# An output projection begun inside the attention that feeds it

## The chip, the cores and the metric

One core of one Trainium2 chip runs the whole program as a single launch, in float32. The time is the device time of that core in microseconds (us); several executions are made and their median is given. One more execution is taken by the hardware profiler, which gives the span and all rows below.

## The reference, cut to what matters

The model is a two-layer encoder over 1024 tokens of width 1024. Each layer has a mixer, a cross attention over a memory of 256 rows, and a mixture of 32 experts. The change touches the cross attention and what is added behind it:

```python
def cross_attention(h, memn, wq, wkv, wo):
    q = (h @ wq).reshape(B, S, X_HEADS, X_HD)             # 4 heads of 128
    kv = (memn @ wkv).reshape(B, M, 2, X_HEADS, X_HD)
    s = jnp.einsum('bqhd,bkhd->bhqk', q, kv[:, :, 0]).astype(F32) * (X_HD ** -0.5)
    p = jax.nn.softmax(s, axis=-1)
    o = jnp.einsum('bhqk,bkhd->bqhd', p.astype(kv.dtype), kv[:, :, 1]).reshape(B, S, X_W)
    return o @ wo                                         # (1024 x 512) @ (512 x 1024)

    # in the layer
    h = rmsnorm(x, c_norm[i])
    x = x + cross_attention(h, memn, c_wq[i], c_wkv[i], c_wo[i])
    h = rmsnorm(x, f_norm[i])
    x = x + hier_moe(h, ...)
```

## The kernel before, in words

The program is a sequence of phases. Each phase has its own semaphores. At its end all engines meet in a barrier, SyncE clears the phase's semaphores (14 for the cross attention), and all engines meet again before the next phase's first instruction. So a phase ends for everybody when its last engine is done. Tokens are in eight blocks of 128. PSUM has eight banks of 512 floats; `m.bank(b, n)` is bank b, and a read of 1024 columns covers two neighbouring banks.

The phase `cross_attention` goes over four heads. TensorE runs `project(h)` (queries for all tokens into banks 0 and 1, keys into bank 6, values into bank 7), `scores(h)` (eight blocks of 128 x 256 scores into banks 2 to 5) and `outputs(h)`. In the loop, `project(h + 1)` and `scores(h + 1)` stand ahead of `outputs(h)`, so TensorE has the next head's work while the softmax of head h runs. The last head has no next one.

The softmax of a head is a chain: VectorE takes the row maxima of banks 2 to 5 (L1861), ScalarE makes eight exponentials (L1829), VectorE takes the reciprocal (L1865) and scales all eight blocks (L1868). `outputs(h)` then turns the 16 tiles with TensorE (L1792) into banks 0, 1 and 6, 7, ScalarE copies them to SBUF in two instructions (L1842), TensorE makes the head's output in eight products into banks 0 and 1 (L1798), and ScalarE copies it into the head's columns at `MT0` (L1844, semaphore `mixed`). On ScalarE the eight exponentials of head h + 1 are queued behind this copy of head h.

SyncE's queue loads the heads' weights two heads ahead and then, at its end, the four chunks of the output weights `c_wo` (`ahead(sp)`, L168, semaphores `cout0` and `cout1`).

The next phase, `project_add`, multiplies what is in `MT0` with `c_wo` and adds it to x. Chunk c of the contraction is head c. For the first four token blocks the products are ordered by chunk and then by block, into the eight banks (block b has banks 2b and 2b + 1); each of them is two products of 128x512 (L222). VectorE adds a block to x when its last chunk is done (L308, semaphore `summed`), and blocks 4 to 7 wait for a bank pair that an add has freed. Behind the products come the row norm, the turned rows for the router (L235), the router's logits (L248) and their turn (L256). SyncE issues at the head of this phase the gain (L200), the router's weights (L204, L206) and the three weights of the first expert (L1899, `load_first_expert`), then the stores of the normalised rows (L213). `project_add` is used four times; the two behind the cross attentions are called `cout0` and `cout1`. The phase `mixture` with the routing and the experts follows.

Of the kernel before, what the change touches and what calls it, by code (L numbers as in the profile page):

```python
# [24 lines left out]
ACT = mybir.ActivationFunctionType  # L25
# [142 lines left out]
            eng.dma_start(m.a(at[c], D, p0, p1), rows).then_inc(sem, 16)  # L168


def project_add(nc, m, name, w, ww, buf, gain, ahead=None, reload=None, h_dram=None, router=None):

# [10 lines left out]
    with Phase(nc, name) as ph:  # L185
# [5 lines left out]
        with ph.block() as block:  # L191
# [26 lines left out]
            @block.tensor  # L218
            def _(pe):
                def product(c, blk):  # L220
                    for h in range(2):
                        t = nc.tensor.matmul(m.bank(2 * (blk % 4) + h), m.a(MT0 + c * S + blk * P, P),  # L222
                                             m.a(ww[c] + h * BANK, BANK),
                                             start=(c == 0), stop=(c == nfc - 1))
                    if c == nfc - 1:
                        t.then_inc(summed, 1)

                def turn(blk):

                    pe.wait_ge(h_ready, blk + 1)  # L230
                    pe.wait_ge(added, 5 + blk % 2)
                    if blk >= 2:
                        pe.wait_ge(copied, blk - 1)
                    for c in range(KC):
                        t = nc.tensor.transpose(m.bank(2 * (blk % 2), P, at=c * P),  # L235
                                                m.a(h0 + (blk % 2) * D + c * P, P), m.ident())
                    t.then_inc(turned, 1)

                def logits(g):
                    u, z = GROUPS[g]  # L240
                    if g == 0:
                        pe.wait_ge(wr_in, 32 * len(router))
                        pe.wait_ge(added, NB)
                    if g >= 2:
                        pe.wait_ge(lt_ok, g - 1)
                    pe.wait_ge(copied, z)
                    for c in range(KC):
                        t = nc.tensor.matmul(m.bank(4 + 2 * (g % 2), (z - u) * P, p1=NR),  # L248
                                             m.a(wr0 + c * NR, NR), m.a(HT0 + c * S + u * P, (z - u) * P),
                                             start=(c == 0), stop=(c == KC - 1))  # L250
                    t.then_inc(lg_ok, 1)

                def turn_logits(g):
                    pe.wait_ge(lt_ok, g + 1)
                    for u in range(*GROUPS[g]):
                        nc.tensor.transpose(m.bank(ROUTE_BANK, NR, at=u * NR), m.a(lt0 + u * P, P, p1=NR),  # L256
                                            m.ident(NR))

                for c in range(nfc):
                    pe.wait_ge(w_in[c], 16 * len(w(c)))  # L260
                    for blk in range(4):
                        product(c, blk)
                for blk in range(4, NB):
                    pe.wait_ge(added, blk - 3)
                    for c in range(nfc):
                        product(c, blk)
                    if blk >= 6:
                        turn(blk - 6)
                for blk in range(2, NB):
                    turn(blk)  # L270
                    if router is not None and blk in (4, 6):
                        logits(blk // 2 - 2)
                    if router is not None and blk in (5, 7):
                        turn_logits(blk // 2 - 2)
                if router is not None:
                    logits(2)
                    turn_logits(2)
# [1432 lines left out]
        .then_inc(m.ahead[f"cross{layer}"][3 * (h % 2) + t], 16)  # L1710


def cross_attention(nc, m, d, layer, ahead):

    w0 = W0
    q0 = w0 + 6 * KC * P
# [7 lines left out]
    with Phase(nc, f"cross{layer}") as ph:  # L1724
# [4 lines left out]
        with ph.block() as block:  # L1729
# [9 lines left out]
            def _(pe):  # L1739
# [31 lines left out]
                def scores(h):  # L1771
                    s = h % 2
                    pe.wait_ge(q_ok, h + 1)
                    pe.wait_ge(kv_ok, 2 * h + 1)
                    if h >= 1:
                        pe.wait_ge(exped, h)
                    for u in range(NB):
                        x = nc.tensor.matmul(m.bank(2 + u // 2, M_LEN, at=(u % 2) * M_LEN),
                                             m.a(q0 + s * S + u * P, P), m.a(k0 + s * M_LEN, M_LEN),
                                             start=True, stop=True)  # L1780
                    x.then_inc(scored, 1)

                def outputs(h):
                    s = h % 2
                    pe.wait_ge(p_ok, h + 1)
                    pe.wait_ge(kv_ok, 2 * min(h + 2, XH))
                    pe.wait_ge(q_ok, min(h + 2, XH))
                    if h >= 1:
                        pe.wait_ge(mixed, h)
                    for b in range(2):  # L1790
                        for u in range(NB):
                            x = nc.tensor.transpose(m.bank(6 * b, P, at=u * P),  # L1792
                                                    m.a(e0 + (s * NB + u) * M_LEN + b * P, P), m.ident())
                        x.then_inc(p_turned, 1)
                    pe.wait_ge(pt_ok, 2 * h + 2)
                    for half in range(2):
                        for b in range(2):
                            x = nc.tensor.matmul(m.bank(half), m.a(v0 + s * M_LEN + b * P, P),  # L1798
                                                 m.a(pt0 + b * S + half * BANK, BANK),
                                                 start=(b == 0), stop=(b == 1))  # L1800
                    x.then_inc(pv, 1)
# [3 lines left out]
                for h in range(XH):  # L1805
                    if h + 1 < XH:
                        project(h + 1)
                        scores(h + 1)
                    outputs(h)

            @block.scalar
            def _(act):
                def copies(h):
                    s = h % 2
                    act.wait_ge(qp, h + 1)
                    nc.scalar.activation(m.a(q0 + s * S, S), m.bank(0, S), ACT.Copy).then_inc(q_ok, 1)
                    act.wait_ge(kp, h + 1)
                    nc.scalar.activation(m.a(k0 + s * M_LEN, M_LEN), m.bank(6, M_LEN),
                                         ACT.Copy).then_inc(kv_ok, 1)
                    act.wait_ge(vp, h + 1)  # L1820
                    nc.scalar.activation(m.a(v0 + s * M_LEN, M_LEN), m.bank(7, M_LEN),
                                         ACT.Copy).then_inc(kv_ok, 1)

                def exps(h):
                    s = h % 2
                    c = sm0 + 24 * s
                    act.wait_ge(neg_ok, h + 1)
                    for u in range(NB):
                        x = nc.scalar.activation(m.a(e0 + (s * NB + u) * M_LEN, M_LEN),  # L1829
                                                 m.bank(2 + u // 2, M_LEN, at=(u % 2) * M_LEN), ACT.Exp,  # L1830
                                                 bias=m.a(c + 8 + u, 1), scale=SCALE,
                                                 accum_out=m.a(c + 16 + u, 1))
                    x.then_inc(exped, 1)

                copies(0)
                exps(0)
                for h in range(XH):
                    if h + 1 < XH:
                        copies(h + 1)
                    for b in range(2):  # L1840
                        act.wait_ge(p_turned, 2 * h + b + 1)
                        nc.scalar.activation(m.a(pt0 + b * S, S), m.bank(6 * b, S), ACT.Copy).then_inc(pt_ok, 1)  # L1842
                    act.wait_ge(pv, h + 1)
                    nc.scalar.activation(m.a(MT0 + h * S, S), m.bank(0, S), ACT.Copy).then_inc(mixed, 1)  # L1844
                    if h + 1 < XH:
                        exps(h + 1)

# [725 lines left out]
def program(nc, d, out, stop=None):  # L2573
# [38 lines left out]
    for layer in range(2):  # L2612
        if layer == 1:
# [3 lines left out]
            ]  # L2617
        steps += [
            lambda L=layer: cross_attention(nc, m, d, L, lambda eng: load_chunks(
                m, eng, f"cout{L}", rows(d["c_wo"][L]), CO_W)),  # L2620
            lambda L=layer: project_add(nc, m, f"cout{L}", rows(d["c_wo"][L]), CO_W, CO_BUF, d["f_norm"][L],
                                        ahead=lambda eng: load_first_expert(m, eng, d, L), h_dram=h_dram,
                                        router=((d["f_w_grp"][L], d["f_b_grp"][L], 0, NG),
                                                (d["f_w_exp"][L], d["f_b_exp"][L], NG, NR))),
            lambda L=layer: mixture(nc, m, d, L, table, h_dram, y_dram,
# [65 lines left out]
```

## Time and profile before

| | |
|---|---|
| median of 3 runs | 3264.79 us (3262.13 to 3264.84) |
| the profiled execution's own time | 3264.69 us |
| its span from the first to the last instruction | 3263.1 us |
| TensorE matmul busy | 2927.6 us, 90% of the span |
| VectorE, ScalarE, GpSimd busy | 862.2, 708.8, 198.3 us |
| mean granted TensorE clock | 0.950 of full |

Times in the rows are in us from the start of the span. PE is TensorE with its matmuls, PEld its weight loads, DVE VectorE, ACT ScalarE, SP SyncE; a q behind the name is the engine's sequencer, which issues transfers and waits. L222 is line 222 of the kernel before. A matmul's end is modelled by the profiler. The granted clock is 1.00 when TensorE has its full 2.4 GHz and 0.50 at 1.2 GHz; a mean between the two is a stretch with some of each.

### The profile page before, as it was taken

Reading aid. Unit: us, or ns where it says so; the run is one execution under the profiler, and the core shown is the slowest. Engines: PE = TensorE matmul, PEld = TensorE weight load, DVE = VectorE, ACT = ScalarE, POOL = GpSimd, SP = SyncE. Lnnn points to the kernel's source line nnn. Section 1 sums busy time; section 2 is a strip of 40 time slices with the busy share of each in tenths; the row PEclk is TensorE's granted clock in tenths of the full one; section 3 lists DMA queues with packets and bytes.
Section 4 is the critical chain, followed back from the end, with each engine's and each line's share of the span. In section 5 each row is a group of like instructions: output and inputs, shape, how many; then the busy total and the mean of one; then the engine's idle time right before and its main releaser. Section 6 shows DMA issues by size and latency. Waiting matters only on the chain. (4 is left out here: it accounts for less than half of the span.)

```text
span 3263.1 us, 29975 instructions
## 1 busy us (share of the span) xinstructions
PE 2927.6 (90%) x10794; PEld 1530.4 (47%) x10794; DVE 862.2 (26%) x1743; ACT 708.8 (22%) x1346; POOL 198.3 (6%) x253
## 2 busy tenths in 40 slices
PE   6989998989999896999999689998998869999993
PEld 4844554546545543444444345445455434444441
DVE  4433344655511123000000216244121230000004
ACT  2124444010002221111111214233122201111112
POOL 0030000000000002000000200000000020000002
PEclk8999999999999997999999889999999979999997
DMA  5181020111311034899999910012020259999996
GB/s 158 78 346 43 13 71 14 51 52 39 131 30 50 15 131 154 349 410 405 406 410 402 321 45 14 1 39 59 0 65 18 122 182 390 403 401 411 402 409 265
DMA packets 166407, 596.01 MB, mean 183 GB/s; under 512 B 41480, under 2 KB 103816, under 8 KB 139306
## 3 DMA queue, kind: packets, MB, share of 16 engines
q1 hardware_dynamic: 132218, 484.02, 39.3%
q0 software_dynamic: 22656, 75.55, 6.1%
q10 hardware_dynamic: 11440, 35.20, 2.8%
q8 instruction: 58, 0.95, 0.1%
q14 instruction: 35, 0.29, 0.0%
HBM read 523.36 MB, written 71.37 MB: 182 GB/s over the span
## 5 line engine op out<-in xcount | busy, mean ns | idle before, releaser
L2261 PE MATMUL psum<-sbuf 128*128 128x512 f32 x1024 | 453.4, 601 | 3.4 <-ACT sbuf L2377 2.2
L222 PE MATMUL psum<-sbuf 128*128 128x512 f32 x768 | 334.4, 597 | 11.3 <-PEq L153 11.3
L2261 PEld LDWEIGHTS psum<-sbuf 128*128 128x128 f32 x1024 | 194.1, 192 | 239.2 <-issue 234.3
L222 PEld LDWEIGHTS psum<-sbuf 128*128 128x128 f32 x768 | 146.6, 192 | 195.2 <-issue 195.2
L2303 PE MATMUL psum<-sbuf 128*128 128x512 f32 x512 | 230.0, 603 | 1.4 <-ACT sbuf L2391 1.4
L2273 PE MATMUL psum<-sbuf 128*64 128x512 f32 x512 | 226.6, 595 | 2.2 <-ACT sbuf L2377 2.2
L2275 PE MATMUL psum<-sbuf 128*64 128x512 f32 x512 | 226.6, 596 | 0.0
L2449 DVE TENSOR_TENSOR sbuf<-sbuf,psum 128x512 f32<-128x512 f32 x32 | 22.0, 688 | 620.0 <-PE psum L2261 618.4
L1479 PE MATMUL psum<-sbuf 128*128 128x512 f32 x384 | 170.7, 606 | 9.0 <-issue 9.0
L843 PE MATMUL psum<-sbuf 128*128 128x512 f32 x384 | 170.7, 605 | 6.9 <-DVE sbuf L1063 3.7
L1180 PE MATMUL psum<-sbuf 128*128 128x512 f32 x384 | 169.2, 600 | 6.0 <-PEq L153 6.0
L2303 PEld LDWEIGHTS psum<-sbuf 128*128 128x128 f32 x512 | 96.6, 194 | 113.6 <-issue 111.5
L2453 DVE TENSOR_TENSOR sbuf<-sbuf,psum 64x512 f32<-64x512 f32 x32 | 22.1, 691 | 416.2 <-ACT sbuf L2386 416.2
L2273 PEld LDWEIGHTS psum<-sbuf 128*64 128x64 f32 x512 | 67.5, 137 | 134.0 <-issue 127.9
L1753 PE MATMUL psum<-sbuf 128*128 128x512 f32 x256 | 115.0, 609 | 10.9 <-PEq L153 6.1
L1479 PEld LDWEIGHTS psum<-sbuf 128*128 128x128 f32 x384 | 74.2, 195 | 102.5 <-issue 102.5
L308 DVE TENSOR_TENSOR sbuf<-psum,sbuf 128x1024 f32<-128x1024 f32 x32 | 39.2, 1225 | 312.1 <-PE psum L222 312.1
L2315 PE MATMUL psum<-sbuf 128*64 128x512 f32 x512 | 118.6, 606 | 3.1 <-ACT sbuf L2391 3.1
L843 PEld LDWEIGHTS psum<-sbuf 128*128 128x128 f32 x384 | 74.0, 194 | 100.3 <-issue 93.0
L1354 DVE CUSTOM_DVE_ANT_0 sbuf<-sbuf,psum 128x1024 f32<-128x1024 f32 x64 | 78.2, 1221 | 160.3 <-PE psum L1195 159.6
L1180 PEld LDWEIGHTS psum<-sbuf 128*128 128x128 f32 x384 | 72.9, 192 | 97.2 <-issue 97.2
L2377 ACT ACTIVATE sbuf<-psum 128x1024 f32<-128x1024 f32 x64 | 51.9, 810 | 270.8 <-PE psum L2250 269.9
(323 smaller groups left out, 3537.8 us busy)
## 6 DMA issues: line engine op xcount, KB each, us to landing
sbuf<-in_f_w_gate SPq DMA_DIRECT2D x64, 2048.0 KB, 13.5
sbuf<-in_f_w_up SPq DMA_DIRECT2D x64, 2048.0 KB, 18.1
sbuf<-in_f_w_down SPq DMA_DIRECT2D x64, 2048.0 KB, 18.1
y_slots<-sbuf POOLq DMA_DIRECT2D x48, 512.0 KB, 19.9
y_slots<-sbuf ACTq DMA_DIRECT2D x32, 512.0 KB, 11.6
sbuf<-in_e_w_in SPq DMA_DIRECT2D x24, 512.0 KB, 3.9
sbuf<-in_x SPq DMA_DIRECT2D x2, 4096.0 KB, 15.5
spectra<-sbuf ACTq DMA_DIRECT2D x8, 1024.0 KB, 3.9
```

What stands on the lines that cost most here:

```text
L222: t = nc.tensor.matmul(m.bank(2 * (blk % 4) + h), m.a(MT0 + c * S + blk * P, P), m.a(ww[c] + h * BANK, BANK), start=(c == 0), stop=(c == n ...
L843: y = nc.tensor.matmul(m.bank(4 * s + h), m.a(HYW0 + (n % 2 * KC + c) * P, P), m.a(HT0 + c * S + h * BANK, BANK), start=(c == 0), stop=(c ...
L1180: x = nc.tensor.matmul(m.bank(bank + h), m.a(w0 + (t * KC + c) * P, P), m.a(HT0 + c * S + h * BANK, BANK), start=(c == 0), stop=(c == KC - 1))
L1354: nc.vector.tensor_tensor_reduce(m.a(e_at[u % 3] + s * S, S), m.a(mh0 + (NB - 1 - u) * P, S), m.bank(2 * s, S), 1.0, -3.0e38, ALU.add, ALU ...
L1479: x = nc.tensor.matmul(m.bank(b + h), m.a(w0 + (t * KC + c) * P, P), m.a(HT0 + c * S + h * BANK, BANK), start=(c == 0), stop=(c == KC - 1))
L1753: x = nc.tensor.matmul(m.bank(b), m.a(w(0, c), P), m.a(HT0 + c * S + b * BANK, BANK), start=(c == 0), stop=(c == KC - 1))
L2261: x = nc.tensor.matmul(m.bank(b), m.a(xt0 + c * P, P), m.a(wat[0][t] + c * EH, EH), start=(c == 0), stop=(c == KC - 1))
L2273: g = nc.tensor.matmul(m.bank(7, p1=SMALL), xt, m.a(wat[1][0] + c * EH, EH), start=(c == 0), stop=(c == KC - 1))
L2275: u = nc.tensor.matmul(m.bank(7, p0=SMALL), xt, m.a(wat[1][1] + c * EH, EH), start=(c == 0), stop=(c == KC - 1))
L2303: x = nc.tensor.matmul(m.bank(5 + h), m.a(ht0 + c * P, P), m.a(wat[0][2] + c * D + h * BANK, BANK), start=(c == 0), stop=(c == HC - 1))
L2315: x = nc.tensor.matmul(m.bank(5, p0=h * SMALL, p1=(h + 1) * SMALL), ht, m.a(wat[1][2] + c * D + h * BANK, BANK), start=(c == 0), stop=(c = ...
L2377: nc.scalar.activation(m.a(xt0 + s * D, w), m.bank(0, w), ACT.Copy).then_inc(xt_ok, 1)
```

## The change

Three of the four heads are already there while the last head's softmax runs. In both cross attentions TensorE now makes the products of chunks 0 to 2 for two token blocks within the attention's phase: those of block 3 (into banks 6 and 7) ahead of the last head's `outputs`, those of block 0 (into banks 0 and 1) behind it. For this the last head's transposes go to banks 0 to 3 in place of 0, 1, 6, 7, and its output to banks 4 and 5 in place of 0 and 1. The PSUM contents stay over the barrier. In `project_add` blocks 0 and 3 then get only their last chunk, with the accumulation going on; blocks 1 and 2 get all four, and the order of the rest is as it was.

```diff
-def project_add(nc, m, name, w, ww, buf, gain, ahead=None, reload=None, h_dram=None, router=None):
+def project_add(nc, m, name, w, ww, buf, gain, ahead=None, reload=None, h_dram=None, router=None,
+                begun=()):
...
                 for c in range(nfc):
                     pe.wait_ge(w_in[c], 16 * len(w(c)))
                     for blk in range(4):
-                        product(c, blk)
+                        if blk not in begun or c == nfc - 1:
+                            product(c, blk)
...
-def cross_attention(nc, m, d, layer, ahead):
+def cross_attention(nc, m, d, layer, ahead, wo_name):
...
+                def out_product(blk):
+
+                    for c in range(XH - 1):
+                        pe.wait_ge(m.ahead[wo_name][c], 16)
+                        pe.wait_ge(mixed, c + 1)
+                        for half in range(2):
+                            nc.tensor.matmul(m.bank(2 * blk + half), m.a(MT0 + c * S + blk * P, P),
+                                             m.a(CO_W[c] + half * BANK, BANK), start=(c == 0), stop=False)
+
                 def outputs(h):
                     s = h % 2
+                    turn_bank, out_bank = ((0, 2), 4) if h == XH - 1 else ((0, 6), 0)
...
-                            x = nc.tensor.transpose(m.bank(6 * b, P, at=u * P),
+                            x = nc.tensor.transpose(m.bank(turn_bank[b], P, at=u * P),
...
-                            x = nc.tensor.matmul(m.bank(half), m.a(v0 + s * M_LEN + b * P, P),
+                            x = nc.tensor.matmul(m.bank(out_bank + half), m.a(v0 + s * M_LEN + b * P, P),
...
+                    if h == XH - 1:
+                        out_product(3)
                     outputs(h)
+                out_product(0)
...
-                        nc.scalar.activation(m.a(pt0 + b * S, S), m.bank(6 * b, S), ACT.Copy).then_inc(pt_ok, 1)
+                        nc.scalar.activation(m.a(pt0 + b * S, S), m.bank(turn_bank[b], S), ACT.Copy).then_inc(pt_ok, 1)
                     act.wait_ge(pv, h + 1)
-                    nc.scalar.activation(m.a(MT0 + h * S, S), m.bank(0, S), ACT.Copy).then_inc(mixed, 1)
+                    nc.scalar.activation(m.a(MT0 + h * S, S), m.bank(out_bank, S), ACT.Copy).then_inc(mixed, 1)
...
-                m, eng, f"cout{L}", rows(d["c_wo"][L]), CO_W)),
+                m, eng, f"cout{L}", rows(d["c_wo"][L]), CO_W), f"cout{L}"),
...
-                                        ahead=lambda eng: load_first_expert(m, eng, d, L), h_dram=h_dram,
+                                        ahead=lambda eng: load_first_expert(m, eng, d, L), h_dram=h_dram, begun=(0, 3),
```

## Rows read from the trace of the kernel before

**Rows 1.** The page: busy time of each engine, its share, its instructions.

```profile
PE 2927.6 (90%) x10794; PEld 1530.4 (47%) x10794; DVE 862.2 (26%) x1743; ACT 708.8 (22%) x1346; POOL 198.3 (6%) x253
```

**Rows 2.** Busy time by stage: stretch, its length, engines, granted clock, transfers' share, GB/s.

```profile
1172.00:1236.00 64.00, 58.05 (x196) 28.57 (x194) 20.39 (x20) 20.09 (x30) 0.00 (x0) 0.95 0.16 66
1300.00:1840.00 540.00, 536.72 (x1858) 233.59 (x1858) 21.38 (x31) 83.70 (x124) 46.42 (x60) 1.00 0.98 390
...
2671.00:3216.00 545.00, 539.51 (x1871) 234.51 (x1869) 21.38 (x31) 84.30 (x125) 47.45 (x61) 1.00 0.95 383
```

**Rows 3.** Timeline, layer 0, last head: start, length, instruction, count, [idle before, what ended it].

```profile
1122.71 1.91 PE L1792 MATMUL psum<-sbuf 128*128 128x128 f32 x16
1125.78 3.70 PE L1798 MATMUL psum<-sbuf 128*128 128x512 f32 x8 [1.15 <-ACT sbuf L1842]
...
1129.52 1.02 ACT L1844 ACTIVATE sbuf<-psum 128x1024 f32<-128x1024 f32 x1 [3.79 <-PE psum L1798]
...
1136.80 3.67 PE L1792 MATMUL psum<-sbuf 128*128 128x128 f32 x16 [7.32 <-DVE sbuf L1868]
...
1141.59 5.39 PE L1798 MATMUL psum<-sbuf 128*128 128x512 f32 x8 [1.11 <-ACT sbuf L1842]
...
1143.46 0.34 PEld L1798 LDWEIGHTS psum<-sbuf 128*128 128x128 f32 x1 [0.52 <-issue]
1144.31 0.34 PEld L1798 LDWEIGHTS psum<-sbuf 128*128 128x128 f32 x1 [0.52 <-issue]
...
1147.01 1.02 ACT L1844 ACTIVATE sbuf<-psum 128x1024 f32<-128x1024 f32 x1 [5.48 <-PE psum L1798]
...
1149.39 23.84 PE L222 MATMUL psum<-sbuf 128*128 128x512 f32 x55 [2.41 <-PEq L153]
```

**Rows 4.** Timeline of TensorE, layer 1, the same place.

```profile
2508.32 3.67 PE L1792 MATMUL psum<-sbuf 128*128 128x128 f32 x16 [7.33 <-DVE sbuf L1868]
2513.11 5.70 PE L1798 MATMUL psum<-sbuf 128*128 128x512 f32 x8 [1.11 <-ACT sbuf L1842]
2521.20 24.27 PE L222 MATMUL psum<-sbuf 128*128 128x512 f32 x56 [2.39 <-PEq L153]
```

**Rows 5.** By stage: from the last head's transposes to its output, both layers.

```profile
1136.80:1147.00 10.20, 9.06 (x24) 5.36 (x24) 0.00 (x0) 2.05 (x2) 0.00 (x0) 0.60 0.00 0
...
2508.30:2518.80 10.50, 9.37 (x24) 5.50 (x24) 0.00 (x0) 2.05 (x2) 0.00 (x0) 0.58 0.00 0
```

**Rows 6.** By stage, the first products of six phases; timeline of two of these starts.

```profile
879.10:882.50 3.40, 3.36 (x5) 1.56 (x6) 0.00 (x0) 0.00 (x0) 0.00 (x0) 0.55 0.58 216
...
2379.50:2384.10 4.60, 4.59 (x7) 2.01 (x8) 0.00 (x0) 0.00 (x0) 0.00 (x0) 0.63 0.00 0
1149.40:1153.00 3.60, 3.60 (x9) 1.69 (x10) 0.00 (x0) 0.00 (x0) 0.00 (x0) 1.00 0.72 159
2521.20:2525.00 3.80, 3.80 (x9) 1.79 (x10) 0.00 (x0) 0.00 (x0) 0.00 (x0) 1.00 0.72 167
...
879.14 11.19 PE L222 MATMUL psum<-sbuf 128*128 128x512 f32 x22 [3.56 <-PEq L153]
...
2250.11 8.37 PE L222 MATMUL psum<-sbuf 128*128 128x512 f32 x15 [2.92 <-PEq L153]
```

**Rows 7.** Issues of the output weights: timeline of layer 0; time to landing, both layers.

```profile
1055.34 2.14 SPq L168 DMA_DIRECT2D sbuf<-in_c_wo  x4
...
DMA to landing us min/median/max: 5.1/6.9/8.1
```

**Rows 8.** Timeline, layer 0: the end of `project_add` and the first issue behind it.

```profile
1235.18 0.31 PE L256 MATMUL psum<-sbuf 36*128 36x36 f32 x2 [0.47 <-ACT sbuf L324]
...
1236.86 0.33 SPq L1948 DMA_DIRECT2D sbuf<-in_c_iota  x1
```

**Rows 9.** First expert's weights by line: lengths of the issues, first and last start; landing.

```profile
L1899 SPq DMA_DIRECT2D sbuf<-in_f_w_down x2: 431/432/432, 1154.0 to 2525.9; - x2
...
DMA to landing us min/median/max: 8.1/12.6/17.0
```

More of the change, by code:

```diff
@@ L1837, in _ @@
                 for h in range(XH):
+                    turn_bank, out_bank = ((0, 2), 4) if h == XH - 1 else ((0, 6), 0)
                     if h + 1 < XH:
```

## The prediction

> **What bounds the kernel now.** I read the page first. TensorE is busy for 2927.6 of 3263.1 us [rows 1], so what I have to find is TensorE time that is lost, and then whether work saved at two places far from the end still reaches the end. Second, busy time by stage: in the two long expert stretches TensorE has 536.72 of 540.00 us and 539.51 of 545.00 us of matmuls [rows 2]; the reader should see that TensorE sets the pace there, and that the transfers, though 98% and 95% busy, are not waited for. Between a cross attention and the experts, from 1172 to 1236, TensorE again has 58.05 of 64.00 us while transfers fall to a share of 0.16 [rows 2]: the weight transfers have come to rest there. So what is gained before that point shifts everything behind it.
>
> Third, the timeline around the last head of the first cross attention [rows 3]. TensorE finishes head 2's output at 1125.78 + 3.70 = 1129.48 and starts head 3's transposes at 1136.80: 7.32 us idle, ended by VectorE's scaling of the exponentials (L1868). ScalarE copies head 2's output first (1129.52 to 1130.54), then come eight exponentials, the reciprocal and the scaling. That is one dependent chain, and nothing in the change shortens it. The second layer shows 7.33 us [rows 4].
>
> Fourth, the clock. Before the gap 16 transposes take 1.91 us, after it 3.67 us; the eight output matmuls take 3.70 us before and 5.39 us after, with weight loads 1144.31 - 1143.46 = 0.85 us apart in the slow part [rows 3], where the fast pitch is 0.43. The granted clock is 0.60 on average from 1136.8 to 1147.0 and 0.58 in layer 1 [rows 5], a mixture of the levels 1.2 and 2.4 GHz. It is back at full before the projection: 1.00 there [rows 6].
>
> Last, the end of the phase. The last copy of ScalarE ends at 1147.01 + 1.02 = 1148.03, the projection's first product starts at 1149.39 [rows 3]: 1.36 us of barriers and semaphore clearing, which begins when the last engine is done. TensorE itself was done at 1146.98 and sits idle for 2.41 us.
>
> **The change, part by part.** The pitch of a 128x512 product at full clock: the first 55 products of the projection take 23.84 us in layer 0, the first 56 take 24.27 us in layer 1 [rows 3, 4], so one more product is 0.43 us (23.84 / 55 is 0.433, with the last one's tail in it).
>
> Removed: for blocks 0 and 3 the projection skips chunks 0 to 2, that is 2 blocks x 3 chunks x 2 halves = 12 products, 12 x 0.43 = 5.16 us a layer. They stood on the path: TensorE runs them back to back at the head of the phase, and VectorE's adds wait for the last chunk, whose order is unchanged. The tail of the phase keeps its pattern and comes 5.16 us sooner after the phase's start.
>
> Added, block 3: six products ahead of head 3's transposes, 6 x 0.43 = 2.58 us. They need heads 0 to 2, and the last of these copies ends at 1130.54. The first four products run until 1129.48 + 4 x 0.43 = 1131.20, so the fifth doesn't wait either, and the block ends at 1132.06. The transposes can't start before 1136.80. Cost: nothing, hidden by the 7.32 us gap, of which 4.74 us stay idle; without that cover it would cost 2.58 us. Behind these products stand the transposes, for which ScalarE's copies and the barrier wait, so a late weight would cost in full. The weights are issued by 1055.34 + 2.14 = 1057.48 and land within 8.1 us [rows 7]: some 64 us early. The new banks change no size: the copies read as many columns as before, and banks 4 and 5 were last read by the exponentials, which are over. Between a waste of 0.1 us and a gain of 0.1 us I take nothing for banks and added waits; all these waits are on things long done.
>
> Added, block 0: six products after head 3's output, 2.58 us. ScalarE's last copy runs beside them (1.02 us), so the last engine to finish is now TensorE, at 1146.98 + 2.58 = 1149.56 in place of 1148.03: 1.53 us later. Does the barrier cost more when TensorE is last? In the next phase it is last: it ends at 1235.18 + 0.31 = 1235.49 and SyncE's first issue is at 1236.86 [rows 8], 1.37 us, the same as 1.36. So the phase starts 1.53 us later, and with it the issues on SyncE's queue of gain, router weights and first expert. These have time: the first expert is issued by 1154.0 and lands within 17.0 us [rows 9], and is used behind the barrier at 1236.
>
> Sum at an unchanged clock: 1.53 - 5.16 = -3.63 us a layer. The second layer gives the same with its idle 2.39 us [rows 4], -3.64. Together -7.27.
>
> The clock is the unknown cost. Two places. First, the gap before the transposes shrinks from 7.32 to 4.74 us. Lower bound: the clock stays full; transposes and output would then take (1125.78 - 1122.71) + 3.70 = 6.77 us as for head 2, in place of 1146.98 - 1136.80 = 10.18 and 2518.81 - 2508.32 = 10.49 [rows 3, 4]: -3.41 and -3.72. Upper bound: it falls later and returns later, and all eight output products and the six new ones go at 0.855: 8 x 0.855 = 6.84 in place of 5.39 and 5.70 (+1.45, +1.14), and 6 x 0.855 - 2.58 = +2.55 each. The nearest rows are the idle times ahead of the other phases: after 3.56 and after 2.92 us the first products run at half clock, and so they do at all four such starts with idle times in between [rows 6]. 4.74 us is more than any of these, so I take it that the clock falls all the same, and returns under the output products as it does now. The term is zero.
>
> The Trainium skill has a rule for this place (TensorE: Matmul & The Clock Gate, section "Why this matters for your kernels"): idle gaps between bursts of matmuls are to be kept short, as the clock goes back to half in a long one. It goes with my zero; only if the shortened gap were short in its sense would the sum be -14.4.
>
> Second, the projection's start. At the four starts named, the loss is the length times the missing clock: 3.40 x 0.45 = 1.53 us at the first, 4.60 x 0.37 = 1.70 at the last [rows 6]. Ahead of the projections changed here the idle time is 2.41 us and the clock stayed at 1.00 [rows 3, 6], so close under 2.92 that I doubt it stays in every execution. After the change this idle time is some 1.4 us, further from harm. I count half of one such loss, 0.8 us, as an average gain (0 to 3.3 as bounds).
>
> Total: 3264.69 - 7.27 - 0.8 = 3256.6. That is against the profiled execution's own 3264.69; the median of the runs is 3264.79, so both stand for one state, and I say 3256.5. A change within 0.2% (6.5 us) can hardly be told from none here.
>
> **The rivals.**
> *The clock survives the shortened gap.* -7.27 - 3.41 - 3.72 gives 3250.3. For it: the products fill a third of the gap. Against: every idle time from 2.92 us up in [rows 6] is followed by half clock.
>
> *The half clock lasts longer* (on the other side). The clock falls later in the gap, and so returns later: in the projection in place of the output products. Per layer 3.63 - 1.45 - 2.55 leaves -0.37, so a loss of 0.37, and 0.05 in layer 1; with the projection's first products at half too (1.53 to 1.70) +2.0 and +1.7. That is 3265.1 to 3268.4. It decides once some 8.5 products more than now (3.63 / 0.425) run at half in a layer. For it: an idle stretch and short transposes come just ahead. Against: the clock came back within the output products in both layers, and the busy stretch is now longer. A half of it, in one layer, would leave about 3261.
>
> *The experts are paced by transfers, from the first expert's issue on.* That issue comes 1.53 us later, so 3264.69 + 2 x 1.53 = 3267.7, slower. For it: a share of 0.98 at 390 GB/s. It decides if the queue never rests between that issue and the end. Against: it rests at 0.16 from 1172 to 1236, and TensorE has no gaps in the expert stretches [rows 2]. The Trainium skill (Perfetto Trace Analysis, section "Roofline") puts the ceiling of a single core's 16 DMA engines at about 435 GB/s. By that, an estimate, the weights of 32 experts (three of 1024 x 512 floats each, 201 MB) would need 463 us of the 540, so the transfers would have slack, as the trace says.
>
> **How the numbers follow.** The sum as worked out: 0.78 (0.70 of it faster by over 0.2%, 0.08 within, where a half clock takes back a little). The clock survives: 0.07, faster. The half clock lasts longer: 0.11 (0.09 within, 0.02 slower). Paced by transfers: 0.04 (0.03 within, 0.01 slower). So faster 0.77, same 0.20, slower 0.03. The range reaches down to the surviving clock, 3250.5, and up to 3260.5, where one layer has lost most of its gain; above lie most of the last two rivals, about 0.13, below some 0.03.
>
> **What would show it.** In the changed profile: six products right behind head 2's output, an idle time before the transposes of about 4.7 us still ended by VectorE's scaling; transposes of some 3.7 us (half clock) rather than 1.9; six products behind head 3's output with the copy under them; 1.36 us from their end to the projection; 100 products in place of 112 (seven blocks of 16) ahead of the first turn of the normalised rows; and the expert stretches as long as before. The prediction fails if the products of block 3 wait for anything, if the clock is at half when the projection starts, or if the experts' stretch grows by what was saved.

## The result, and the profile after

The changed kernel takes 3244.76 us (median of 4 runs, 3243.65 to 3245.48) against 3264.36 for the kernel before; the ratio is 0.9943, 95% interval 0.9930 to 0.9955. That is 19.6 us less by the medians. By the ratio it is 18.6 us (15 to 23); in the experiments below, the microseconds beside a ratio are the ratio times the median of the kernel before, measured with it. The forecast was 3256.5 with a range of 3250.5 to 3260.5, so the direction was right and the size was not: the gain is 2.4 times what was forecast.

The timeline of TensorE in layer 0 of the changed kernel, in the columns of [rows 3]:

```profile
1129.14 3.70 PE L1810 MATMUL psum<-sbuf 128*128 128x512 f32 x8 [1.15 <-ACT sbuf L1858]
1132.67 5.31 PE L1791 MATMUL psum<-sbuf 128*128 128x512 f32 x12
1140.16 1.97 PE L1804 MATMUL psum<-sbuf 128*128 128x128 f32 x16 [2.17 <-DVE sbuf L1884]
1143.28 3.70 PE L1810 MATMUL psum<-sbuf 128*128 128x512 f32 x8 [1.15 <-ACT sbuf L1858]
1146.82 5.31 PE L1791 MATMUL psum<-sbuf 128*128 128x512 f32 x12
1153.47 21.70 PE L223 MATMUL psum<-sbuf 128*128 128x512 f32 x50 [1.34 <-PEq L153]
```

L1791 is `out_product`. A record is one instruction in the trace; the x in a row counts records. The code makes six products in each call, and each call has left twelve records and taken 5.31 us, where the prediction had six records and 2.58. So the idle time before the transposes is 2.17 us, not 4.74. The transposes take 1.97 us and the output products 3.70 us: both at full clock, against 3.67 and 5.39 in [rows 3]. The stretches by stage show the same in the column of the granted clock (the one ahead of the last two), for the gap, for transposes and output, and for the start of the projection:

```profile
1132.84:1140.16 7.32, 5.15 (x13) 1.94 (x12) 2.49 (x2) 4.67 (x17) 0.00 (x0) 1.00 0.00 0
1140.16:1146.98 6.82, 5.67 (x25) 3.52 (x26) 0.00 (x0) 1.94 (x2) 0.00 (x0) 1.00 0.00 0
1153.50:1157.10 3.60, 3.60 (x9) 1.69 (x10) 0.00 (x0) 0.00 (x0) 0.00 (x0) 1.00 0.66 154
```

1.00 in the second row stands against 0.60 in [rows 5]. Layer 1, the counterpart of [rows 4]:

```profile
2494.13 5.31 PE L1791 MATMUL psum<-sbuf 128*128 128x512 f32 x12
2501.61 1.97 PE L1804 MATMUL psum<-sbuf 128*128 128x128 f32 x16 [2.17 <-DVE sbuf L1884]
2504.73 3.70 PE L1810 MATMUL psum<-sbuf 128*128 128x512 f32 x8 [1.16 <-ACT sbuf L1858]
```

The timeline of all engines has the projection ahead of the first turn in one row, and, further on, the end of that phase and the first issue behind it, the counterpart of [rows 8]:

```profile
1153.47 38.01 PE L223 MATMUL psum<-sbuf 128*128 128x512 f32 x88 [1.34 <-PEq L153]
```

```profile
1228.82 0.31 PE L257 MATMUL psum<-sbuf 36*128 36x36 f32 x2 [0.47 <-ACT sbuf L326]
...
1230.50 0.33 SPq L1964 DMA_DIRECT2D sbuf<-in_c_iota  x1
```

These are 88 records, not the 100 expected. From the projection's first product to that issue it is 1230.50 - 1153.47 = 77.03 us, against 1236.86 - 1149.39 = 87.47 before [rows 3, 8]: 10.44 us less, not 5.16.

### The profile page after: what moved, and what is told of

It reads as the page before. It is cut to its first block and busy times, and to the rows that moved or that the text cites. A ratio compares the mean times of both kernels' runs of the same rounds, so it can differ in the third digit from the quotient of the medians.

```text
span 3243.9 us, 29987 instructions
## 1 busy us (share of the span) xinstructions
PE 2920.7 (90%) x10794; PEld 1528.6 (47%) x10794; DVE 862.5 (27%) x1743; ACT 708.5 (22%) x1346; POOL 200.0 (6%) x253
## 5 line engine op out<-in xcount | busy, mean ns | idle before, releaser
L2277 PE MATMUL psum<-sbuf 128*128 128x512 f32 x1024 | 452.8, 601 | 2.4 <-ACT sbuf L2393 2.2
L223 PE MATMUL psum<-sbuf 128*128 128x512 f32 x720 | 314.0, 598 | 9.1 <-PEq L153 9.1
L2277 PEld LDWEIGHTS psum<-sbuf 128*128 128x128 f32 x1024 | 194.1, 192 | 237.5 <-issue 232.5
L2319 PE MATMUL psum<-sbuf 128*128 128x512 f32 x512 | 227.6, 598 | 1.4 <-ACT sbuf L2407 1.4
L223 PEld LDWEIGHTS psum<-sbuf 128*128 128x128 f32 x720 | 137.6, 192 | 181.7 <-issue 181.7
L1481 PE MATMUL psum<-sbuf 128*128 128x512 f32 x384 | 170.6, 606 | 9.0 <-issue 9.0
L845 PE MATMUL psum<-sbuf 128*128 128x512 f32 x384 | 170.8, 605 | 6.9 <-DVE sbuf L1065 3.7
L1182 PE MATMUL psum<-sbuf 128*128 128x512 f32 x384 | 169.3, 600 | 6.0 <-PEq L153 6.0
L2319 PEld LDWEIGHTS psum<-sbuf 128*128 128x128 f32 x512 | 95.8, 192 | 112.0 <-issue 110.0
L1755 PE MATMUL psum<-sbuf 128*128 128x512 f32 x256 | 115.0, 609 | 10.9 <-PEq L153 6.1
L1481 PEld LDWEIGHTS psum<-sbuf 128*128 128x128 f32 x384 | 74.2, 195 | 102.4 <-issue 102.4
L845 PEld LDWEIGHTS psum<-sbuf 128*128 128x128 f32 x384 | 74.2, 194 | 100.2 <-issue 93.0
L1182 PEld LDWEIGHTS psum<-sbuf 128*128 128x128 f32 x384 | 73.0, 193 | 97.2 <-issue 97.2
## 6 DMA issues: line engine op xcount, KB each, us to landing
y_slots<-sbuf POOLq DMA_DIRECT2D x48, 512.0 KB, 19.8
```

The source lines that it names most:

```text
L845: y = nc.tensor.matmul(m.bank(4 * s + h), m.a(HYW0 + (n % 2 * KC + c) * P, P), m.a(HT0 + c * S + h * BANK, BANK), start=(c == 0), stop=(c ...
L1182: x = nc.tensor.matmul(m.bank(bank + h), m.a(w0 + (t * KC + c) * P, P), m.a(HT0 + c * S + h * BANK, BANK), start=(c == 0), stop=(c == KC - 1))
L1481: x = nc.tensor.matmul(m.bank(b + h), m.a(w0 + (t * KC + c) * P, P), m.a(HT0 + c * S + h * BANK, BANK), start=(c == 0), stop=(c == KC - 1))
L1755: x = nc.tensor.matmul(m.bank(b), m.a(w(0, c), P), m.a(HT0 + c * S + b * BANK, BANK), start=(c == 0), stop=(c == KC - 1))
L2277: x = nc.tensor.matmul(m.bank(b), m.a(xt0 + c * P, P), m.a(wat[0][t] + c * EH, EH), start=(c == 0), stop=(c == KC - 1))
L2319: x = nc.tensor.matmul(m.bank(5 + h), m.a(ht0 + c * P, P), m.a(wat[0][2] + c * D + h * BANK, BANK), start=(c == 0), stop=(c == HC - 1))
```

## Where the time came from

The reading can be held against two stretches of each layer. The first runs from the end of head 2's output products to the projection's first product; the second from there to the first issue of the expert phase. The rest is the span less each layer's time from the attention's first product to that issue; no edit touches it. Between the two lies the attention up to the end of head 2's output, which no edit touches either: 121.48 us in every layer but four. In layer 1 of `block0_again`, `unused_six`, `unused_three` and `ten_hidden` it took 119.78, as the granted clock was 1.00 from its first product on; elsewhere that product starts at half clock, as in [rows 6]. All are from the profiled execution of each kernel, in us, worked out from starts in the timeline (labels as in the experiments below; `before_again` is the kernel before, profiled a second time).

| kernel | first, layer 0 | second, layer 0 | first, layer 1 | second, layer 1 | sum against before | the rest |
|---|---|---|---|---|---|---|
| before | 19.91 | 87.47 | 20.21 | 87.64 | | 2804.9 |
| before_again | 19.92 | 87.48 | 20.33 | 87.70 | +0.2 | 2802.5 |
| the change | 20.63 | 77.03 | 20.62 | 77.27 | -19.7 | 2805.4 |
| after_again | 20.64 | 77.02 | 20.62 | 77.11 | -19.8 | 2799.1 |
| twelve_again | 19.91 | 97.73 | 20.33 | 97.97 | +20.7 | 2807.1 |
| block3_only | 16.56 | 81.40 | 16.54 | 82.80 | -17.9 | 2799.9 |
| block0_only | 24.19 | 81.31 | 24.24 | 81.34 | -4.2 | 2800.0 |
| block0_again | 24.02 | 81.22 | 22.29 | 81.61 | -6.1 | 2804.6 |
| unused_six | 16.56 | 87.64 | 19.24 | 87.46 | -4.3 | 2801.8 |
| unused_three | 20.10 | 87.56 | 19.24 | 87.41 | -0.9 | 2803.4 |
| both_ahead | 19.31 | 76.98 | 19.30 | 77.48 | -22.2 | 2809.6 |
| ten_hidden | 16.56 | 77.96 | 16.54 | 77.73 | -26.4 | 2804.3 |
| ten_again | 16.55 | 77.96 | 16.53 | 78.29 | -25.9 | 2796.8 |

The rest lies between 2796.8 and 2809.6 without any order, so single executions differ by several us where nothing was edited. The four stretches of the kernel before differ by 0.2 us in all between its two profiles, so they tell more of an edit than the span does. They aren't free of the clock: the two profiles of block 0 alone differ by 1.9 us.

The theory was revised after the result: one float32 product of 128x512 in the code leaves two records, 0.43 us apart, and costs 0.86 us. Then a layer saves 12 x 0.86 = 10.32 us in the projection. Block 3 costs nothing, as 5.16 us fit into 7.32. Block 0 ends 5.16 us after the output, and the copy covers 1.05 of it, so the phase starts 4.11 us later. The clock, kept over 2.17 us, gives 3.41 and 3.72. Sum: 2 x (4.11 - 10.32) - 7.13 = -19.55 us. Measured in the stretches: -19.7. The rivals were that a product costs 0.43 us and the clock falls (-7.3), with the surplus from somewhere else in the program.

## The experiments

**The price of a product.** `twelve_again` is the kernel before, with the twelve products made twice.

```diff
+                for blk in again:
+                    for c in range(nfc - 1):
+                        pe.wait_ge(w_in[c], 16 * len(w(c)))
+                        for h in range(2):
+                            nc.tensor.matmul(m.bank(2 * blk + h), m.a(MT0 + c * S + blk * P, P),
+                                             m.a(ww[c] + h * BANK, BANK), start=(c == 0), stop=(c == nfc - 2))
                 for c in range(nfc):
```

> The kernel before, with the twelve products that the change moves made twice at the head of both projections (the first copy is overwritten, so the output is unchanged). It prices a product of the program. As predicted, one product is one record of 0.43 us: +5.16 us a layer, +10.3 us in all. The revised theory, that one float32 product of 128x512 leaves two records 0.43 us apart and so costs 0.86 us: +10.3 us a layer, +20.6 us in all, with 24 more records of the projection's line in each layer.

Measured: ratio 1.0061 (1.0047 to 1.0075), +19.9 us (15 to 24); in the stretches +20.7. The timeline of TensorE has the added products as 24 records for twelve products of the code:

```profile
1153.81 10.54 PE L264 MATMUL psum<-sbuf 128*128 128x512 f32 x24 [2.41 <-PEq L153]
1164.18 26.34 PE L223 MATMUL psum<-sbuf 128*128 128x512 f32 x61
```

From the first to the next line's start it is 10.37 us, 0.86 us a product. The predicted price of 0.43 falls.

**Block 3 alone.** Nothing is done behind the output.

```diff
-                out_product(0)
...
-  ... begun=(0, 3),
+  ... begun=(3,),
```

> The change with block 3 alone: six products ahead of the last head's transposes, nothing behind its output. As predicted (0.43 us a product, the clock falls in what is left of the gap): -2.58 us a layer, -5.2 us in all. The revised theory: six products are 5.16 us, all hidden, the gap shrinks to 2.17 us and the clock stays full (3.41 and 3.72 us): -5.16 - 3.41 and -5.16 - 3.72, -17.5 us in all. If the surplus came from elsewhere in the program, the clock would read 0.6 under the output products, as before.

Measured: ratio 0.9947 (0.9932 to 0.9961), -17.3 us (-22 to -13); stretches -17.9. Both layers show transposes and output products at full clock; the rows of layer 0:

```profile
1128.75 5.31 PE L1791 MATMUL psum<-sbuf 128*128 128x512 f32 x12
1136.24 1.96 PE L1804 MATMUL psum<-sbuf 128*128 128x128 f32 x16 [2.18 <-DVE sbuf L1883]
1139.36 3.70 PE L1810 MATMUL psum<-sbuf 128*128 128x512 f32 x8 [1.16 <-ACT sbuf L1857]
1145.47 14.83 PE L223 MATMUL psum<-sbuf 128*128 128x512 f32 x34 [2.41 <-PEq L153]
```

So with block 3 alone about nine tenths of the gain are there. A by-product is the start of the projection in layer 1, where the idle time is 2.39 us again. The second row is that stretch by stage, with the granted clock at 0.58:

```profile
2503.07 22.92 PE L223 MATMUL psum<-sbuf 128*128 128x512 f32 x49 [2.39 <-PEq L153]
```

```profile
2503.10:2507.00 3.90, 3.90 (x6) 1.70 (x7) 0.00 (x0) 0.00 (x0) 0.00 (x0) 0.58 0.77 168
```

49 records at full clock would take 0.59 + 48 x 0.43 = 21.23 us; 1.69 us are lost. The prediction's doubt about the 2.4 us ahead of the projection was fair: in other executions it does cost. So it does in layer 0 of `both_ahead` below:

```profile
1153.57 6.89 PE L223 MATMUL psum<-sbuf 128*128 128x512 f32 x12 [2.41 <-PEq L153]
```

Twelve records at full clock would take 0.59 + 11 x 0.43 = 5.32 us; 1.57 us are lost. In the other twelve of fourteen places with 2.39 to 2.41 us ahead of the projection nothing was lost, nor in any of the twelve with 1.32 to 1.55 us.

**Block 0 alone**, twice.

```diff
-                    if h == XH - 1:
-                        out_product(3)
...
-  ... begun=(0, 3),
+  ... begun=(0,),
```

> The change with block 0 alone: six products behind the last head's output, the gap of 7.3 us left as it was. Both theories have the clock fall in that gap. Revised: saved 5.16, added 5.16 behind an output whose copy covers 1.05 us, so the phase starts 4.11 us later: -1.05 us a layer, -2.1 us in all. As predicted: saved 2.58, 1.53 us later, the same -1.05 us a layer; the two differ in the start of the projection, 4.1 or 1.5 us later behind the output.

Measured: ratio 0.9972 (0.9962 to 0.9982), -9.1 us (-12 to -6); stretches -4.2. In layer 0 the clock falls in the gap of 7.33 us, as before, and the projection starts 1154.08 - 1147.59 = 6.49 us after the output's end, in place of 2.41: 4.1 us later, as revised, not 1.5.

```profile
1137.22 3.68 PE L1804 MATMUL psum<-sbuf 128*128 128x128 f32 x16 [7.33 <-DVE sbuf L1882]
1142.01 5.58 PE L1810 MATMUL psum<-sbuf 128*128 128x512 f32 x8 [1.11 <-ACT sbuf L1856]
1147.43 5.31 PE L1791 MATMUL psum<-sbuf 128*128 128x512 f32 x12
1154.08 6.25 PE L223 MATMUL psum<-sbuf 128*128 128x512 f32 x14 [1.34 <-PEq L153]
```

The runs went further than the stretches, so it was run again, with the kernel before against itself.

> Block 0 alone a second time. The two stages it touches gave -4.2 us together in its profile, the whole runs -9.1 (-12.4 to -5.9). If the rest is the clock's chance in stages that the edit doesn't touch, the runs come out nearer to -4 this time; if it is an effect of the edit, at -9 again.

> The kernel before against itself, for what the comparison calls a difference where there is none, and for a second profile of its stages. Every theory: 0, within 0.1%; the last head's transposes in 3.7 us in both layers.

Measured: `block0_again` 0.9987 (0.9978 to 0.9996), -4.2 us (-7 to -1); `before_again` 1.0001 (0.9992 to 1.0010). The second time the runs agree with the stretches (-6.1). Both are lower than the -2.1 worked out; the second stretch is about 1 us shorter than 87.5 - 5.2 in both layers. The traces place this 1 us in the transposes and products for the router's logits, behind the projection. In the kernel before, layer 0:

```profile
1211.38 3.68 PE L235 MATMUL psum<-sbuf 128*128 128x128 f32 x16 [1.38 <-DVE sbuf L301]
1214.98 7.89 PE L248 MATMUL psum<-sbuf 128*36 128x512 f32 x16
```

In `block0_only` the same rows take 3.49 and 7.06 us, and the granted clock over the two is 0.85 in place of 0.77: it comes back to full sooner. Ahead of them the projection is 5.15 us shorter, as worked out. Why the clock comes back sooner there isn't shown. In layer 1 of the second profile of block 0 alone the clock was also back before the output products. So the -9.1 of the first time isn't an effect of the edit that comes back; what made it is open.

**The clock alone.** `unused_six` adds six products to the kernel before and saves nothing; `unused_three` has `range(1)` for the halves.

```diff
+                def unused():
+                    for c in range(XH - 1):
+                        pe.wait_ge(m.ahead[wo_name][c], 16)
+                        pe.wait_ge(mixed, c + 1)
+                        for half in range(2):
+                            nc.tensor.matmul(m.bank(6 + half), m.a(MT0 + c * S + 3 * P, P),
+                                             m.a(CO_W[c] + half * BANK, BANK), start=(c == 0), stop=(c == XH - 2))
...
+                    if h == XH - 1:
+                        unused()
                     outputs(h)
```

> The kernel before, with six products in the gap of the last head's softmax, into banks that the transposes then overwrite, so nothing is saved and the output is unchanged. It prices the clock alone. If the clock is kept by the shortened gap: transposes in 1.9 us and output products in 3.7 us, -3.41 and -3.72, -7.1 us in all although twelve products are added. If the clock falls all the same, or a product is 0.43 us and the gap stays 4.7 us: 0.

Measured: ratio 0.9985 (0.9976 to 0.9994), -4.9 us (-8 to -2); a kernel with 12 products more is faster. In layer 0 the first stretch is 16.56 us, 3.35 less than before, as worked out. In layer 1 the clock fell although the gap was as short:

```profile
2496.45 5.31 PE L1788 MATMUL psum<-sbuf 128*128 128x512 f32 x12
2503.94 3.05 PE L1800 MATMUL psum<-sbuf 128*128 128x128 f32 x16 [2.18 <-DVE sbuf L1878]
2508.11 5.35 PE L1806 MATMUL psum<-sbuf 128*128 128x512 f32 x8 [1.11 <-ACT sbuf L1852]
```

That is one of eight such places (two layers of the change, `after_again`, `block3_only` and `unused_six`). So filling the gap to 2.17 us keeps the clock mostly, not always.

> The kernel before, with three unused products in the gap: two records each, 2.58 us, so that 4.74 us of idle time are left, which is what the prediction believed the change to leave. If its step on the clock held for that gap: the clock falls, transposes of some 3.7 us, 0 in all (within 2 us). If any work in the gap keeps the clock: -7.1 us.

Measured: ratio 0.9995 (0.9987 to 1.0004), -1.6 us (-4 to +1). The rows of layer 0, and the stage of transposes and output with its clock at 0.59:

```profile
1131.54 2.74 PE L1788 MATMUL psum<-sbuf 128*128 128x512 f32 x6
1139.04 3.68 PE L1800 MATMUL psum<-sbuf 128*128 128x128 f32 x16 [4.76 <-DVE sbuf L1878]
1143.83 5.57 PE L1806 MATMUL psum<-sbuf 128*128 128x512 f32 x8 [1.11 <-ACT sbuf L1852]
```

```profile
1139.00:1149.40 10.40, 9.25 (x24) 5.48 (x24) 0.00 (x0) 2.05 (x2) 0.00 (x0) 0.59 0.00 0
```

In layer 1 it fell as well, during the transposes (3.13 us). So with 4.76 us left idle the clock fell in both layers: the prediction's step on the clock was right for the gap it had in mind. The gap was another one.

**Other places for the same products.** `after_again` is the change itself on the same chip.

> The changed kernel itself, beside the next three on one chip. Both theories: as measured, 19.6 us faster than before (18 to 21).

Measured: 0.9944 (0.9929 to 0.9959), -18.3 us (-23 to -13), medians 3242.08 and 3262.41; stretches -19.8.

`both_ahead` puts both blocks into the gap; block 0's products wait there for the copy of head 2's output out of banks 0 and 1 (that line isn't shown):

```diff
-  turn_bank, out_bank = ((0, 2), 4) if h == XH - 1 else ((0, 6), 0)
+  turn_bank, out_bank = ((2, 4), 2) if h == XH - 1 else ((0, 6), 0)
...
                         out_product(3)
+                        out_product(0)
                     outputs(h)
-                out_product(0)
```

> The change with both blocks' products ahead of the last head's transposes (these in banks 2 to 5). Revised: twelve products are 10.32 us against a gap of 7.32 us, so the transposes start 3.0 us late, but nothing is behind the output; the clock stays full. Per layer -10.32 + 3.0 and -3.41 or -3.72, -21.8 us in all, 2.2 us better than the change. As predicted (0.43 us a product): 5.16 us fit into the gap, -5.16 a layer and at most -7.1 for the clock, -17.5 at best.

Measured: 0.9920 (0.9907 to 0.9933), -26.1 us (-30 to -22); stretches -22.2. The transposes start when the products end, with no idle time, 10.14 us after head 2's output in place of 7.32 (the -21.8 worked out lies at the edge of the runs' interval):

```profile
1134.10 10.46 PE L1791 MATMUL psum<-sbuf 128*128 128x512 f32 x24
1144.40 1.91 PE L1804 MATMUL psum<-sbuf 128*128 128x128 f32 x16
```

`ten_hidden` puts ten products where TensorE waits and leaves two in the projection; the first insertion stands in `outputs`, behind the transposes (`begun` names pairs of block and chunk, and `out_product` takes its chunks and halves):

```diff
+  turn_bank, out_bank = ((2, 4), 2) if h == XH - 1 else ((0, 6), 0)
...
+                    if h == XH - 1:
+                        out_product(0, (1,), (0,))
                     pe.wait_ge(pt_ok, 2 * h + 2)
...
+                        out_product(3, range(XH - 1))
+                        out_product(0, (0,))
                     outputs(h)
+                out_product(0, (1,), (1,))
...
+  begun=((3, 0), (3, 1), (3, 2), (0, 0), (0, 1)),
```

> Ten of the twelve products, each put where TensorE waits: eight (6.88 us) in the gap of 7.32 us, one (0.86 us) between transposes and output, where 1.15 us are idle, one behind the output, beside the last copy (1.05 us). The other two stay in the projection. Revised: 8.60 us a layer saved and nothing added, the clock full: -12.0 and -12.3, -24.3 us in all, 4.8 us better than the change. As predicted (0.43 us a product): -4.3 a layer and at most -7.1 for the clock, -15.7 at best.

> The ten products placed in TensorE's waits, a second time, since it had 4 runs. From the revised sum -24.3 us; the first time -30.7 (-35.6 to -26.1) by the runs and -28.1 by the two stages of each layer in the profile. If the sum is right up to the clock's chance, between -24 and -29.

Measured: 0.9906 (0.9891 to 0.9920), -30.7 us (-36 to -26), and the second time 0.9919 (0.9906 to 0.9933), -26.4 us (-31 to -22); stretches -26.4 and -25.9. On the chip of the first time the median was 3233.50 against 3242.08 of the change. TensorE in layer 0:

```profile
1133.82 7.03 PE L1791 MATMUL psum<-sbuf 128*128 128x512 f32 x16
1141.30 1.97 PE L1804 MATMUL psum<-sbuf 128*128 128x128 f32 x16 [0.46 <-DVE sbuf L1887]
1143.11 1.02 PE L1791 MATMUL psum<-sbuf 128*128 128x512 f32 x2
1144.43 3.70 PE L1812 MATMUL psum<-sbuf 128*128 128x512 f32 x8 [0.29 <-ACT sbuf L1861]
1147.97 1.02 PE L1791 MATMUL psum<-sbuf 128*128 128x512 f32 x2
1150.54 1.96 PE L223 MATMUL psum<-sbuf 128*128 128x512 f32 x4 [1.55 <-PEq L153]
```

All three waits are filled and none is longer: the first stretch is 16.56 us as in `block3_only`. This is the fastest version measured. Its stretches are some 2 us better than the -24.3 worked out, from a second stretch about 1 us a layer shorter than 87.5 - 8.6. As with block 0, it is the clock in the router's stage: its 16 records of products take 7.06 to 7.30 us in place of 7.89 and 8.06. The -28.1 in the expectation of `ten_again` counts from the attention's first product, so it holds the 1.7 us by which that part was shorter in layer 1 of the first profile; by the stretches of the table it is -26.4. The -24.3 lies outside the first interval of the runs and inside the second.

## Why the prediction was wrong

**The step that failed** is the pitch: "one more product is 0.43 us". The number is right for a record, and the profile counts records. One float32 product in the code is two of them; a transpose is one. Both terms of the sum were halved by it: 12 products measure 10.4 us, not 5.16, and block 0's six measure 5.3 us (the row of L1791), not 2.58. It could have been read in [rows 3]: the last head's output is two halves by two blocks, four products in the code, not the eight that the description of the kernel gives them, and the row has x8. The prediction's own list of signs has both counts: its 112 are seven blocks of 16, where a block is four chunks by two halves, eight products. The profile's page says it too: its group of L222 has x768, where the four projections (8, 8, 4 and 4 chunks, 8 blocks, 2 halves) make 384 products; after the change it is L223 with x720, 48 fewer for 24 products skipped. `twelve_again` shows the price. The Trainium skill says (FP8 and Floating Point Precision, section "TensorE Precision Notes") that a true FP32 product takes four passes through the array; an estimate from that, if a pass takes its 512 columns at one a cycle of 2.4 GHz, is 0.853 us a product. The trace agrees with 0.86 us in all, in two records.

**What hung on it.** With 5.16 us in the gap, 2.17 us stay idle in place of 4.74, and there the clock's step turned: the rival with 7 in 100 came true, but in another gap than it was put for: the products fill 5.16 of the 7.32 us, where it has a third. It wasn't the step on the clock that was wrong, as `unused_three` shows for 4.76 us, but the length it was asked about. Its ground was weaker than it looked, though. One of its four starts at half clock is that of layer 1's attention, after 3.01 us idle; there the clock stayed at 1.00 in four of thirteen profiles. The delay of the phase's start was 4.1 us a layer, not 1.53 (`block0_only`). The saving was 5.16 us a layer too small and the delay 2.58 us too small, so they cancel in part: without the clock the sum is -12.4 in place of -7.3, and the other 7.1 us are the clock's.

**What held.** Block 3 waits for nothing, and the transposes start 7.32 us after head 2's output as before: 1132.84 to 1140.16. A barrier costs the same when TensorE is last: the projection starts 1.34 us after its last product, against 1.36. Transfers don't pace the experts: the rest of the span is 2805.4 us, 2804.9 before, and the gain reaches the end. The estimate of 0.8 us for the projection's start rests on a loss that exists (`block3_only`, 1.69 us in one layer); its average is smaller as far as seen: by the two places of fourteen, 1.69 and 1.57 us, an estimate is 0.5 us for both layers. In the profiles compared here neither kernel lost any of it, so the term gave nothing. None of the three signs named for a failure came: the products of block 3 waited for nothing, the clock was full at the projection's start, and the rest of the span stayed. They didn't test the price of a product.

**What stays open**: why the clock fell after 2.18 us in one place of eight and stayed after 3.01 us in four of thirteen, why it comes back sooner in the router's stage of some versions, and the several us by which the rest of the span differs from execution to execution.

## What to carry to other kernels

Before a duration is multiplied, count the row's records against the loops in the code; the number of instructions in a group over the number of calls is the factor. A gap on TensorE can be worth more than the work put into it, because the clock that it costs is paid behind it: `unused_six` added work and was faster. And moved work belongs into waits that stand anyway, piece by piece; behind the last product before a barrier it is paid in full but for the copy it runs beside.

## What the runs showed of the hardware

A float32 product of 128x512 leaves two matmul records and takes 0.86 us at full clock, a 128x128 transpose leaves one. Ahead of the last head's transposes TensorE's clock fell after 7.3 us of idle time in all ten places and after 4.76 us in both; after 2.17 us it stayed at 1.00 in seven places of eight. Ahead of the projection it stayed after 2.39 to 2.41 us in twelve places of fourteen, and ahead of layer 1's attention after 3.01 us in four of thirteen. Idle length alone therefore doesn't tell.
